# Second mixer of a two-block layer: the sum of the weights as a 257th column of the values

**Profiler page.** One profiled execution on the slowest core, in us unless ns is written; L12 is line 12 of the kernel. 1 busy time (PEld: TensorE's weight loads), 2 busy tenths in 40 slices (PEclk: granted clock), 3 DMA queues, 4 the chain that ended last, 5 costly groups with the idle time before them and its releaser, 6 DMA issues. The chain is left out here.

```text
span 3522.5 us, 31148 instructions
## 1 busy us (share of the span) xinstructions
PE 2940.8 (83%) x11414; PEld 2078.7 (59%) x11414; DVE 1862.3 (53%) x2353; ACT 1140.3 (32%) x1838; POOL 2395.9 (68%) x1133
## 2 busy tenths in 40 slices
PE   5899999999977676656556765559999999999999
PEld 1687777888853333322222322228888888888887
DVE  0767465432457787868888787761137521111121
ACT  2422345444421111111121111124455344444443
POOL 0444675578936675757677667858767688888887
PEclk9999999999988887877777887769999999999999
DMA  9899743355669999999999999975445445666554
GB/s 414 309 330 354 253 156 115 131 180 191 237 258 426 425 427 425 427 425 427 415 426 427 425 427 424 427 297 206 171 150 193 141 170 192 215 203 203 192 191 167
DMA packets 305988, 1018.99 MB, mean 289 GB/s; under 512 B 21912, under 2 KB 26612, under 8 KB 234412
## 3 DMA queue, kind: packets, MB, share of 16 engines
q1 hardware_dynamic: 228864, 475.59, 38.5%
q0 software_dynamic: 73728, 536.90, 36.2%
q10 hardware_dynamic: 3244, 4.51, 0.3%
HBM read 1012.71 MB, written 4.23 MB: 289 GB/s over the span
## 5 line engine op out<-in xcount | busy, mean ns | idle before, releaser
L662 POOL TENSOR_TENSOR block_weights_lo<-weight_ring,block_weights_hi 128x1024 fp32r<-128x1024 f32 x608 | 1483.0, 2447 | 617.0 <-ACT block_weights_hi L655 516.4
L1745 PE MATMUL banks<-up_rows,pick_diagonal 128*128 128x512 f32 x1024 | 685.7, 832 | 478.4 <-DMA up_rows<-peer_up,picked_experts 422.7
L655 ACT ACTIVATE block_weights_hi<-weight_ring 128x1024 fp32r<-128x1024 f32 x608 | 641.4, 1059 | 981.8 <-PE banks L2781 314.9
L1745 PEld LDWEIGHTS banks<-up_rows,pick_diagonal 128*128 128x128 f32 x1024 | 264.5, 271 | 865.9 <-issue 780.8
L1651 POOL DMA_INDIRECT up_rows<-peer_up,picked_experts x256 | 467.7, 1827 | 337.5 <-PE banks L1745 122.9
L2024 DVE CUSTOM_DVE_ANT_0 down_rows<-down_rows,h_tokens 128x2048 f32<-128x2048 f32 x256 | 584.3, 2291 | 209.5 <-DMA down_rows<-peer_down,picked_experts 205.0
L1643 POOL DMA_INDIRECT down_rows<-peer_down,picked_experts x256 | 438.0, 1711 | 116.5 <-issue 78.1
L1980 DVE SCALAR_TENSOR_TENSOR expert_sum<-up_rows,pick_share,expert_sum 128x2048 f32<-128x2048 f32 x125 | 293.9, 2352 | 53.0 <-ACT pick_share L1857 38.3
L1851 ACT ACTIVATE pick_gelu<-pick_dots 128x2 f32<-128x2 f32 x127 | 25.8, 203 | 862.5 <-DVE pick_dots L2024 862.4
L2226 PE MATMUL banks<-block_weights_hi,h_T_hi 128*128 128x512 f32 x704 | 282.4, 401 | 5.3 <-PEq L1518 5.3
L2228 PE MATMUL banks<-block_weights_hi,h_T_lo 128*128 128x512 f32 x704 | 275.5, 391 | 0.0
(11 more groups left out here) (492 smaller groups left out, 4432.7 us busy)
## 6 DMA issues: line engine op xcount, KB each, us to landing
weight_ring<-w_in SPq DMA_DIRECT2D x232, 1024.0 KB, 4.8
cond_ring<-w_ada SPq DMA_DIRECT2D x128, 512.0 KB, 6.1
weight_ring<-w_ada SPq DMA_DIRECT2D x32, 1024.0 KB, 8.6
weight_ring<-w_out SPq DMA_DIRECT2D x32, 1024.0 KB, 4.9
weight_ring<-peer_query SPq DMA_DIRECT2D x16, 1024.0 KB, 20.9
weight_ring<-w_ret_out SPq DMA_DIRECT2D x8, 1024.0 KB, 5.0
weight_ring<-w_mlstm_out SPq DMA_DIRECT2D x8, 1024.0 KB, 4.9
weight_ring<-w_mem_kv SPq DMA_DIRECT2D x8, 1024.0 KB, 17.6
```

The source lines that it names most:

```text
L655: act.activation(self.hi[:, self.place(slot, h)], ring.tile[:, slot, h * self.HALF:(h + 1) * self.HALF], ACT.Copy).then_inc(self.hi_ready, 1)
L662: pool.tensor_tensor(self.lo[:, at], ring.tile[:, slot, h * self.HALF:(h + 1) * self.HALF], self.hi[:, at], ALU.subtract).then_inc(ring.us ...
L1745: mm = pe.matmul(ps[:, 4 + b], diag[:, G % 2], up[:, p % ROWS, b * CG:(b + 1) * CG], start=(G % PER_TB == 0), stop=(G % PER_TB == PER_TB - ...
```

**Starting point.**

| what | value |
|---|---|
| time, median of 3 runs | 3525.02 us (3524.16 to 3525.29) |
| the profiled execution's own time | 3524.27 us |
| its span in the profile | 3522.5 us |
| TensorE matmuls (PE) busy | 2940.8 us, 83% |
| TensorE weight loads (PEld) busy | 2078.7 us, 59% |
| VectorE (DVE) busy | 1862.3 us, 53% |
| ScalarE (ACT) busy | 1140.3 us, 32% |
| GpSimd (POOL) busy | 2395.9 us, 68% |

**Task.**

```python
att = jnp.einsum('bhcd,bhsd->bhcs', qc, kc) * jnp.exp(d_log - m_t[..., None])
num = jnp.einsum('bhcs,bhse->bhce', att, vc) + ...      # weights times values, 256 wide
den = jnp.sum(att, axis=-1, keepdims=True) + ...        # sum of the same weights
h = num / jnp.maximum(jnp.abs(den), jnp.exp(-m_t)[..., None])
```

**Change tried.** The values of each head get a stride of 257 columns, and the 257th is set to one. One matmul of 257 columns per pair of blocks then gives the numerator and the sum. Each token block has an accumulator bank of its own, and the row of the maximum is written in two halves of 128, one behind each numerator. The buffers that hold the values, and what lies behind them, move by 32 columns per row.

```diff
+LAT_PAD = 32
+MO_LAT, LAT_COLS, CXT_COLS = MO + LAT_PAD, MG + LAT_PAD, 3072 + LAT_PAD
+V_STRIDE = M_DV + 1
...
-                    dst = e.lat[:, j, first:first + CG] if j < TB else e.cxt[:, j - TB, at_context:at_context + CG]
-                    act.activation(dst, out_bank(first_out[c] + j), ACT.Copy).then_inc(cols_out, 1)
+                    cols, at = (e.lat[:, j], first) if j < TB else (e.cxt[:, j - TB], at_context)
+                    dst, src = cols[:, at:at + CG], out_bank(first_out[c] + j)
+                    if first in (MV, MV + CG):
+                        at += (first - MV) // M_DV
+                        dst = cols[:, at:at + 2 * V_STRIDE].rearrange("p (h e) -> p h e", e=V_STRIDE)[:, :, 0:M_DV]
+                        src = src.rearrange("p (h e) -> p h e", e=M_DV)
+                    act.activation(dst, src, ACT.Copy).then_inc(cols_out, 1)
...
+        values = lambda j, h: (lat[:, j, MV + h * V_STRIDE:MV + (h + 1) * V_STRIDE] if j < TB else
+                               cxt[:, j - TB, 2048 + h * V_STRIDE:2048 + (h + 1) * V_STRIDE])
+        value_ones = [cols[:, :, at:at + H * V_STRIDE].rearrange("p b (h e) -> p b h e", e=V_STRIDE)[:, :, :, M_DV] for cols, at in ((lat, MV), (cxt, 2048))]
+        max_rows = ps[:, 6:8, V_STRIDE:V_STRIDE + P]
...
-                pe.matmul(ps[:, V, 0:T], pick[:, d * H + h], M[:, d], start=True, stop=True).then_inc(mrow_done, 1)
+                for tb in range(TB):
+                    mm = pe.matmul(max_rows[:, tb], pick[:, d * H + h], M[:, d, tb * P:(tb + 1) * P], start=True, stop=True, skip_group_check=True)
+                mm.then_inc(mrow_done, 1)
...
+                else:
+                    pe.wait_ge(ones_ready, 2)
...
-                        v = (lat[:, j, MV + h * M_DV:MV + (h + 1) * M_DV] if j < TB else
-                             cxt[:, j - TB, 2048 + h * M_DV:2048 + (h + 1) * M_DV])
-                        pe.matmul(ps[:, U, tb * M_DV:(tb + 1) * M_DV], weight, v, start=begin, stop=end, skip_group_check=True)
-                        mm = pe.matmul(ps[:, V, T + tb:T + tb + 1], weight, ltri[:, 2, 0:1], start=begin, stop=end, skip_group_check=True)
+                        mm = pe.matmul(ps[:, V + tb, 0:V_STRIDE], weight, values(j, h), start=begin, stop=end, skip_group_check=True)
...
-                    x = dve.tensor_scalar(ew[:, n % 2, j], ps[:, V, 0:T], us[:, j, r:r + 1], 0.0, ALU.subtract, ALU.max)
+                    x = dve.tensor_scalar(ew[:, n % 2, j].rearrange("p (b t) -> p b t", b=TB), max_rows, us[:, j, r:r + 1], 0.0, ALU.subtract, ALU.max)
...
-                raw = ps[:, V, T:T + TB]
+                raw = ps[:, V:V + TB, M_DV]
...
-                    num, rec, out = ps[:, U, tb * M_DV:(tb + 1) * M_DV], den[:, 1, tb:tb + 1], hs(tb, h)
+                    num, rec, out = ps[:, V + tb, 0:M_DV], den[:, 1, tb:tb + 1], hs(tb, h)
...
+            for ones_at in value_ones:
+                dve.memset(ones_at, 1.0).then_inc(ones_ready, 1)
...
-            e.lat = sb1("lat_cols", [P, TB, MG])
-            e.cxt = sb1("ctx_cols", [P, TB, 3072])
-            e.lat_split = rounded("lat_split", [P, TB, MG], lat_at)
+            e.lat = sb1("lat_cols", [P, TB, LAT_COLS])
+            e.cxt = sb1("ctx_cols", [P, TB, CXT_COLS])
+            e.lat_split = rounded("lat_split", [P, TB, LAT_COLS], lat_at)
```

More of the change, by code:

```diff
@@ L381, in sums_after @@
             return range(quarters_of(m - 1).start // per if m else 0, quarters_of(m).start // per)
-        cond_acc = (e.lat[:, 0, 11 * CG:12 * CG], e.lat[:, 1, 11 * CG:12 * CG], e.lat[:, 1, 0:CG], sb("cond_acc", [P, CG])[:])
+        cond_acc = (e.lat[:, 0, LAT_COLS - CG:LAT_COLS], e.lat[:, 1, LAT_COLS - CG:LAT_COLS], e.lat[:, 1, 0:CG], sb("cond_acc", [P, CG])[:])
         ROWS_EACH = ADA2 // SUM_GROUPS
@@ L741, in phase_first_block @@
         gate_r = lambda n: cxt[:, :, n * CG:(n + 1) * CG] if n < 3 else lat[:, :, RQ:RQ + CG]
+        col_at = lambda c: MO_LAT + c - MO if MO <= c < MG else c
         gate_m = lambda n: lat[:, :, (RK, MQ, MK, RV)[n]:(RK, MQ, MK, RV)[n] + CG]
-        cols_at = [gate_r(0), gate_r(1), gate_r(2)] + [lat[:, :, c:c + CG] for c in COLS[3:7]] + [gate_r(3)] + [gate_m(n) for n in range(N_OUT)]
+        cols_at = [gate_r(0), gate_r(1), gate_r(2)] + [lat[:, :, col_at(c):col_at(c) + CG] for c in COLS[3:7]] + [gate_r(3)] + [gate_m(n) for n in range(N_OUT)]
         cols_fn = [ACT.Sigmoid] * 3 + [ACT.Silu] * 2 + [ACT.Sigmoid] * 7
@@ L762, in phase_first_block @@
         rot = lambda tb: rotated[:, tb].rearrange("p (g a n) -> p g a n", a=2, n=32)
-        qdec = lambda tb: lat[:, tb, MO:MO + 1024].rearrange("p (h a n) -> p h a n", a=2, n=R_DK)
+        qdec = lambda tb: lat[:, tb, MO_LAT:MO_LAT + 1024].rearrange("p (h a n) -> p h a n", a=2, n=R_DK)
         turned = mix[:, 0:4096].rearrange("p (f a t) -> p f a t", a=2, t=T)
@@ L796, in phase_first_block @@
         PER_SLOT = 3
+        values = lambda j, h: (lat[:, j, MV + h * V_STRIDE:MV + (h + 1) * V_STRIDE] if j < TB else
+                               cxt[:, j - TB, 2048 + h * V_STRIDE:2048 + (h + 1) * V_STRIDE])
+        value_ones = [cols[:, :, at:at + H * V_STRIDE].rearrange("p b (h e) -> p b h e", e=V_STRIDE)[:, :, :, M_DV] for cols, at in ((lat, MV), (cxt, 2048))]
+        max_rows = ps[:, 6:8, V_STRIDE:V_STRIDE + P]
         y_hi, y_lo = y_split_at[:, 0], y_split_at[:, 1]
-        y_cols = lambda k: (RG if k < KB // 2 else MO - KB // 2 * P) + k * P
+        y_cols = lambda k: (RG if k < KB // 2 else MO_LAT - KB // 2 * P) + k * P
         m_hi = lambda k: e.hT_hi[:, k].rearrange("p (b t) -> p b t", b=TB)
@@ L841, in phase_first_block @@
         max_ready, max_turned, m_ready, em_ready = sem("max_ready"), sem("max_turned"), sem("m_ready"), sem("em_ready")
+        ones_ready = sem("value_ones")
         mrow_done, gap_ready, exp_ready = sem("mrow_done"), sem("gap_ready"), sem("exp_ready")
@@ L955, in turn_qk @@
                         j = 2 * (f % 4) + a
-                        src = rotated[:, tb, j * P:(j + 1) * P] if f < 4 else lat[:, tb, MO + j * P:MO + (j + 1) * P]
+                        src = rotated[:, tb, j * P:(j + 1) * P] if f < 4 else lat[:, tb, MO_LAT + j * P:MO_LAT + (j + 1) * P]
                         tr = pe.transpose(ps[:, turn_bank[f], a * T + tb * P:a * T + (tb + 1) * P], src, e.ident[:])
@@ L1461, in _ @@
                     dve.wait_ge(normed, 2)
-                    gate = lat[:, :, MO:MO + 2 * CG]
+                    gate = lat[:, :, MO_LAT:MO_LAT + 2 * CG]
                     dve.tensor_tensor(gate, gate, mem_y, ALU.mult).then_inc(y_ready, 1)
@@ L1545, in phase_peer @@
         keysT = sb("keys_T", [P, HP, P])
+        sb("h2_pad", [P, 4 * LAT_PAD])
         assert next_place(nc) == e.h2_at
@@ L2965, in build @@
                 e.chT_hi = rounded("ctx_h_T_hi", [P, KB, T], chT_at)
-                late = [(tb, at + j * T) for at, width in ((4 * CG, 3 * CG), (10 * CG, CG)) for tb in range(TB) for j in range(width // T)]
+                late = [(tb, at + j * T) for at, width in ((4 * CG, 3 * CG), (10 * CG + LAT_PAD, CG)) for tb in range(TB) for j in range(width // T)]
                 e.chT_lo, e.ch_sum = ([t[:, tb, at:at + T] for tb, at in late] for t in (e.lat_split, e.lat))
```

**After the run.** New time over old: 0.9978, so close to no change.

The kernel after takes 3516.39 us (median of 13 runs, 3514.18 to 3517.98), the kernel before 3524.16 us in runs beside it (13 runs). The ratio is 0.9978, with a 95% interval of 0.997 to 0.9985: 7.8 us less, between 5.3 and 10.6. The profiled execution took 3514.64 us, its span is 3512.9 us, 9.6 us under the span before.

The account below looks back on a forecast made before the run. TensorE was taken to bound the second mixer; 13.5 us saved by removing the sums, less about 1.2 us for the split row of the maximum, gave about 12.3 us less: 3512.7 us, range 3509 to 3518.

Parts of the forecast that it names:

- The limit: Second mixer: TensorE bounds it, busy 14.00 of 14 us at granted clock 1.00; GpSimd busy 5.47, Vector 5.98, DMA share 0.23.
- The gain of the removed sums: Second mixer: dropping 56 separate sum matmuls takes a block pair from 0.65 to 0.41 us, saving 13.5 us.
- The row of the maximum in two halves: Second mixer: two matmuls of 128 columns replace one of 256, 8 times, costing about 1.2 us.
- The moved buffers are off the path: Whole kernel: the moved buffers, like the two memsets, were held to be off the path; no cost was counted.
- The saving lasts: Behind the second mixer: the saving should last, as TensorE works 24.11 of 25 us next and later stages start from its results.
- The way to the other side: Second mixer: 112 passes at half speed from odd 4-byte starts lose 23 us, about 3536 us; slower had chance 0.07.
- the band of 0.2%: Whole kernel: the outcome that the time stays within 0.2% of the kernel before, chance 0.10.

**Why the prediction was right about the time, and where a step of it failed.**

The main cause of the measured 7.8 us: 56 matmuls of one column, two passes each, are gone from a stage in which TensorE is busy without a gap (14.00 of 14 us, before and after). That took 11.7 us out of the mixer, and the moved buffers took 2.2 of them back in other stages. With the sum matmul put back and all else of the change kept, the kernel took 3527.38 us, 11.0 us above the kernel after; with the sums alone left out of the kernel before, it took 3513.36 us, 10.7 us under before.

- *The limit.* TensorE was named as what bounds the second mixer, with GpSimd, VectorE and the transfers waiting for it. This held: the numerators of one unit, to the start of the scores, went from 5.19 to 3.76 us, and the transposes behind the mixer start 12.0 us earlier.
- *The gain of the removed sums*, put at 0.24 us for each of 56 pairs, 13.5 us (0.24 x 56 is 13.4). The mechanism was right and the size too high: 48 pairs went from 0.65 to 0.43 us, 0.22 us each, and the first pair of each of the eight units from 0.57 to 0.43 us, 0.14 us each. That is 11.7 us. The pass of 256 columns had been priced at 0.206 us from the eight passes of the scores, divided by the time to the next matmul; in a steady run it is 0.87 / 4 = 0.217 us. A one-column pass cost (0.65 - 0.43) / 2 = 0.11 us, half of a pass of 256 columns, although it streams one column. In the kernel before each of these 112 passes has a load of 128 columns of weights of its own (median 190 ns); that this load is what sets the 0.11 us was not tried. The Trainium skill (TensorE: Matmul & The Clock Gate, section "LDWEIGHTS (loading the stationary operand)") puts a weight load in ns at its columns divided by 1.2, from which 107 ns would be the estimate for 128 columns; the distance between the passes agrees, with 0.11 us, while the profile's rows of these loads are longer, 190 ns each, and overlap.
- *The row of the maximum in two halves*, put at 1.2 us of cost for eight rows. It was mis-sized: two halves hold TensorE for 0.63 us, and one piece for 0.62 us in a kernel that kept it, so 0.1 us for eight. With the step before, the two errors nearly cancel: 13.5 - 1.2 = 12.3 us were forecast for the mixer, and between its first scores and the transposes behind it the kernel after gained 11.7. That the two came out so close was luck.
- *The moved buffers are off the path.* This step failed. Where the buffers alone were moved, 128 matmuls of the last dense part went from a median of 389 to 397 ns, and the first block lost 0.8 us there and 1.5 us in the projection ahead of the mixers (0.8 and 1.4 us in the kernel after). These matmuls load the low part of the tokens from the latent buffer as weights, and the pad of 32 columns puts half of those blocks at an odd multiple of 128 bytes. With a pad of 64 in the kernel after, which puts all of them at multiples of 256 bytes, these matmuls were at 389 ns again and the kernel took 3512.69 us, 11.6 us under the kernel before.
- *The saving lasts.* It does, apart from what the moved buffers took: the kernel with the pad of 64 carries 12.0 us out of the mixer and is 11.6 us shorter in the whole.
- *The way to the other side*, that passes of 257 columns at odd multiples of 4 bytes run at half speed, did not come about. Only the second and fourth head have such starts. Two pairs of the second head take 0.87 us, and two pairs of 256 columns at multiples of 512 bytes take 0.87 us too.

So the time fell inside the forecast range because the range allowed for a smaller gain, not because the cost of the moved buffers had been seen. The gain was 7.8 us where 12.3 were forecast, and at 0.22% it lies just outside the band of 0.2% that had a chance of 0.10. What stays open: 11.7 less 1.4 and 0.8 is 9.5 us, against the measured 7.8. The interval (5.3 to 10.6 us) holds both, and the two profiled executions, from which the terms are read, differ by 9.6. Single traces differ by some 2 us in other places. One is ahead of the gathers of the experts. The other is the first mixer, where the kernel after went from 1.6 us behind the kernel before to 0.3 ahead of it: between 570 and 580 us its granted clock was 0.83 on average, and 0.66 in the kernel before. The kernel with the pad of 64 shows no such step in the first mixer (it is 0.4 us early on entering it and 0.2 us early on leaving it), so this is not charged to the change.

**What to carry to other kernels.**

A matmul of very few columns is not nearly free: a pass of one column cost 0.11 us here, half of a pass of 256. So a sum over the same weights is cheaper as one more column of the operand that streams anyway. Where a pad or a new stride moves a buffer, look at everyone who loads blocks of it as weights, not only at the stage that wanted the pad, and choose a pad that keeps those starts where they cost nothing (multiples of 256 bytes were enough here). When a gain of a stage is larger than that of the whole, compare start times at a few fixed points of both traces: the loss shows as a step between two of them.

**What the runs showed of the hardware that was not expected.**

- The start address of a weight block in the on-chip memory matters a little. In the kernel after, six matmuls of which two load blocks of rounded fp32 numbers (fp32r) at an odd multiple of 128 bytes take 1.39 us; with the blocks at multiples of 256 bytes they take 1.36 us, some 12 to 15 ns for each load. With a pad of 64 columns in place of 32, which leaves no start at an odd multiple of 128 bytes, all of the matmuls are back at a median of 389 ns. The profile's weight-load rows do not show it (188 ns in both); the matmuls' lengths do (397 and 389 ns). What in the chip causes it was not tried.
- The streaming operand showed nothing of the kind. In the kernel after, the second head's rows of 257 fp32 columns start at odd multiples of 4 bytes, and four passes of them take 668.06 - 667.19 = 0.87 us, 0.217 us a pass, as rows of 256 at multiples of 512 bytes do. The Trainium skill (SBUF — State Buffer, section "Operand start alignment") asks an fp32 operand to start at a multiple of 4 bytes; every start here does, and only the weight blocks showed a difference in time.
